# A hybrid encoder layer: the product with w_pg as seven block products in two more passes of the w_out stage, y written unnormalised and scaled once at the end

## The chip, the core and the metric

One core of a Trainium2 chip runs the whole program. The metric is the device time of one execution in microseconds (us). Names used below: TensorE (PE) multiplies, VectorE (DVE), ScalarE (ACT) and GpSimd (POOL) work on the elements, SyncE (SP) and the queues of ACT and POOL start DMAs. Every engine works through its own list of instructions in order and waits on semaphores.

## The reference, cut to what matters

The layer takes 1024 prompt tokens and 32 sample tokens, 1056 in all. After attention and a state-space branch, `mixed` has 2048 features, and what the change touches is the end:

```
h = h + mixed @ w_out                       # w_out 2048 x 2048
e = rmsnorm(pe @ w_pe) * g_pe
h = h + e * sigmoid(h @ w_pg)               # w_pg 2048 x 2048
y = rmsnorm(h) * g_final
```

## The kernel before, in words

All products are in float32, made of three passes over rounded parts: a high part of the weight by a high and by a low part of the activations, and a low part of the weight by the high part. ScalarE makes high parts (a cast), VectorE makes low parts (a subtraction). Activations stand transposed: features on the partitions, tokens in the free dimension.

`stage_mix` computes h = x + mixed @ w_out. It works on pairs of output row tiles (256 features of h, 8 pairs) and splits a product of two by two blocks into seven block products instead of eight: the two blocks of the output are the two row tiles of a pair, the contraction is cut in two halves of 512, and the tokens are cut in two halves of 528. Each of the seven products has its own left factor (a block of weights or a sum of them, `sums`, made by VectorE) and its own right side (a block of activations or a sum of them, held split in `t_act`, one of seven "sides"). One product is 4 tiles of 128 in the contraction, 3 passes, 2 groups of 264 tokens: 24 matmuls (`product`, L2779). The seven sides for 1024 features of `mixed` fill the buffer, so the stage makes two passes over the 8 pairs: in the first (p = 0 to 7, "opening") the parts of the result go to a scratch tensor `cT`, in the second (p = 8 to 15) they are loaded again (`load_part`), the products of the other 1024 features are added, then x (`residual`), and h goes to `hT` (`store_h`, on POOL's queue). p counts pairs and r or j the seven products in one; ScalarE and VectorE have their steps laid out by hand by p and j: `high` and `low` split the factor of the product three ahead.

Between the passes all seven sides are exchanged while the last pair of the first pass still runs: `reload_side(s)` on POOL waits until the last product on side s is done and starts a DMA of 1 MB, ScalarE casts it (`high_side`, L2793) and VectorE subtracts (`low_side`, L2907). Sides 1, 2, 4 and 6 are sums of blocks. They are prepared in the first pass as "rides": POOL loads four row tiles (`load` in `move_rides`, L2701), VectorE forms the sums (`subtract_rides`, L2912 to L2915), POOL stores them to `tS` (L2705) and waits for the landing, four times in all (r = 0 to 3).

`stage_output` follows. It computes h @ w_pg directly, with no block trick, in two parts: tokens 0 to 511 and tokens 512 to 1055. The split h of one part (16 row tiles) is held in SBUF (`h_hi`, `h_lo`), and for each of 16 output tiles w_pg is loaded and split (`Weights`, VectorE alone, L141 and L146) and multiplied: 48 matmuls of 512 tokens in part 0, 96 of 272 in part 1 (L3193). ScalarE takes the sigmoid out of PSUM, VectorE multiplies it by the scaled e and adds h (`gate`; GpSimd rebuilds h as the sum of its parts, `rejoin`), TensorE transposes the result of the tile before (`turn`, L3181), ScalarE squares it with a running sum (`squares`, L3247) and VectorE writes it times g_final to `y_tok` (`fill`, L3323). At the end of each part `tail` takes the square root and the reciprocal, ScalarE scales two and VectorE two or three token tiles (L3256, L3345), and they are stored. The stores of part 0 run beside part 1.

## Time and profile before

| | us |
|---|---|
| median of 3 runs (lowest to highest) | 2371.38 (2370.35 to 2373.61) |
| the profiled execution, its own time | 2371.48 |
| its span, first to last instruction | 2369.7 |
| TensorE busy | 2201.0 (93%) |
| VectorE busy | 1614.8 (68%) |
| ScalarE busy | 905.7 (38%) |
| moved by DMA | 416 MB, 176 GB/s over the span |

Times in rows are counted from the start of the span. The profiled execution's own time is 1.8 us above its span. Busy time of TensorE comes from modelled ends of matmuls, so distances between starts are the better measure. The stages that the change touches lie at the end: the first pass of `stage_mix` from about 1608 us, its second pass to 1941 us, `stage_output` to the end.

### The profile page before, as it was taken

To read this page: it belongs to the slowest core of one execution; us is meant where nothing else is said; L and a number is where in the kernel's file an instruction comes from. 1 tells how busy PE (TensorE), PEld (TensorE's weight loads), DVE (VectorE), ACT (ScalarE), POOL (GpSimd) and SP (SyncE) were. 2 spreads that over 40 slices of the span, in tenths; PEclk is the share of its full clock that TensorE was granted. 3 is DMA by queue.
4 is the path that set the end of the run, shared out by engine and by line. 5 is a ranking of instruction groups with operands and counts; after the bars stand their busy time and mean duration, and the time that the engine had idled before them with its cause. 6 is when DMAs were issued, how large, how long until landed. Compare 5 with 4: busy or idle time off the path is not lost. (4 is left out here: it accounts for less than half of the span.)

```text
span 2369.7 us, 44123 instructions
## 1 busy us (share of the span) xinstructions
PE 2201.0 (93%) x16355; PEld 2109.5 (89%) x16355; DVE 1614.8 (68%) x2941; ACT 905.7 (38%) x1843; POOL 315.3 (13%) x412
## 2 busy tenths in 40 slices
PE   3999999999999999999889978978999999999995
PEld 3999999999899999999868867978999988889995
DVE  6778767667786888887446656767656666667663
ACT  6442333333533333334466646233343331113112
POOL 0011000000011211121153410000101211111110
PEclk7999999999999999999989989999999999999997
DMA  8484444444557888886377645463654665345332
GB/s 246 139 269 112 140 121 145 138 128 145 196 184 212 228 229 226 219 231 183 113 226 239 201 161 195 127 218 131 211 204 165 218 233 170 113 124 188 103 99 98
DMA packets 360527, 416.14 MB, mean 176 GB/s; under 512 B 75744, under 2 KB 294472, under 8 KB 352992
## 3 DMA queue, kind: packets, MB, share of 16 engines
q1 hardware_dynamic: 306096, 263.34, 37.8%
q0 software_dynamic: 28224, 106.10, 13.1%
q10 hardware_dynamic: 26032, 44.35, 5.7%
q8 instruction: 112, 1.84, 0.3%
q14 instruction: 63, 0.52, 0.1%
HBM read 265.68 MB, written 139.35 MB: 171 GB/s over the span
## 5 line engine op out<-in xcount | busy, mean ns | idle before, releaser
L767 PE MATMUL acc<-t_act,w_hi 128*128 128x264 f32 x5376 | 887.2, 287 | 10.2 <-DVE zb L1329 7.7
L767 PEld LDWEIGHTS acc<-t_act,w_hi 128*128 128x128 f32 x5376 | 748.2, 189 | 16.7 <-issue 15.4
L767 PE MATMUL acc<-t_act,w_lo 128*128 128x264 f32 x2688 | 548.2, 285 | 0.0
L767 PEld LDWEIGHTS acc<-t_act,w_lo 128*128 128x128 f32 x2688 | 417.3, 189 | 0.0
L2779 PE MATMUL m_acc<-m_t_act,m_hi 128*128 128x264 f32 x1792 | 295.5, 287 | 15.6 <-ACT m_acc L2822 9.7
L1322 DVE TENSOR_TENSOR w_lo<-w_raw_f,w_hi 128x512 fp32r<-128x512 f32 x288 | 197.8, 687 | 138.4 <-ACT w_hi L977 138.1
L977 ACT CAST w_hi<-w_raw_f 128x512 fp32r<-128x512 f32 x288 | 178.1, 618 | 264.7 <-PE acc L767 244.6
L2779 PEld LDWEIGHTS m_acc<-m_t_act,m_hi 128*128 128x128 f32 x1792 | 252.4, 191 | 16.5 <-issue 15.7
L3193 PE MATMUL post_acc<-h_hi,w_post_hi 128*128 128x272 f32 (+1 forms) x768 | 211.0, 329 | 5.8 <-PEq L2583 2.9
L3193 PE MATMUL post_acc<-h_hi,w_post_lo 128*128 128x272 f32 (+1 forms) x768 | 208.2, 325 | 0.0
L3193 PE MATMUL post_acc<-h_lo,w_post_hi 128*128 128x272 f32 (+1 forms) x768 | 208.1, 325 | 0.0
L2779 PE MATMUL m_acc<-m_t_act,m_lo 128*128 128x264 f32 x896 | 184.8, 288 | 0.0
L3193 PEld LDWEIGHTS post_acc<-h_hi,w_post_hi 128*128 128x128 f32 x768 | 129.4, 190 | 17.8 <-DVE h_lo L3294 3.3
L2779 PEld LDWEIGHTS m_acc<-m_t_act,m_lo 128*128 128x128 f32 x896 | 141.1, 191 | 0.0
L3193 PEld LDWEIGHTS post_acc<-h_lo,w_post_hi 128*128 128x128 f32 x768 | 129.8, 190 | 10.9
L3193 PEld LDWEIGHTS post_acc<-h_hi,w_post_lo 128*128 128x128 f32 x768 | 129.0, 190 | 11.5
L2953 DVE TENSOR_TENSOR m_lo<-m_raw,m_hi 128x512 fp32r<-128x512 f32 x96 | 66.0, 688 | 57.9 <-ACT m_hi L2806 57.9
L3247 ACT ACTIVATE junk<-y_ps 128x128 f32<-128x128 f32 (+1 forms) x144 | 37.2, 275 | 172.7 <-PE y_ps L3181 172.7
L3308 DVE TENSOR_TENSOR h<-h,gate_sig 128x512 f32<-128x512 f32 (+1 forms) x32 | 22.7, 709 | 107.3 <-ACT gate_sig L3240 107.3
L661 POOL DMA_DIRECT2D zT<-zb x80 | 43.3, 542 | 339.8 <-DVE zb L1338 145.0
L3143 POOL TENSOR_TENSOR total<-h_hi,h_lo 128x512 f32 (+3 forms) x32 | 50.0, 1564 | 286.2 <-DVE h L3311 275.9
L2806 ACT CAST m_hi<-m_raw 128x512 fp32r<-128x512 f32 x96 | 59.2, 620 | 64.0 <-PE m_acc L2779 60.7
(435 smaller groups left out, 3619.5 us busy)
## 6 DMA issues: line engine op xcount, KB each, us to landing
w_raw_f<-in_w_in_dram SPq DMA_DIRECT2D x96, 512.0 KB, 4.1
w_raw<-in_w_pg_dram SPq DMA_DIRECT2D x64, 512.0 KB, 4.7
cT<-zb SPq DMA_DIRECT2D x22, 1056.0 KB, 4.3
zb<-cT POOLq DMA_DIRECT2D x88, 264.0 KB, 6.0
zT<-zb POOLq DMA_DIRECT2D x80, 264.0 KB, 3.9
m_raw<-in_w_out_dram SPq DMA_DIRECT2D x32, 512.0 KB, 5.5
eT<-e_out ACTq DMA_DIRECT2D x16, 528.0 KB, 3.1
m_x_res<-xT SPq DMA_DIRECT2D x8, 1056.0 KB, 6.3
```

What stands on the lines that cost most here:

```text
L661: pool.dma_start(d["zT"][row:row + P, tok:tok + HN], zb[b][:, i]).then_inc(z_put[i], 16)
L767: mm = pe.matmul(out[:, c, 0:QN], w[:, k, :], t_act[:, SIDE[r], x, k, c * QN:(c + 1) * QN], start=(opens and k == 0 and m == 0), stop=(k = ...
L977: nc.scalar.copy(w_hi[n % RING_W][:], factor(p, r)).then_inc(hi_done, 1)
L1322: TT_(w_lo[n % RING_W][:], factor(n // 7, n % 7), w_hi[n % RING_W][:].bitcast(F32), ALU.subtract) \
L2779: mm = pe.matmul(out[:, c, 0:QN], w[:, k, :], t_act[:, MSIDE[r], x, k, c * QN:(c + 1) * QN], start=(opens and k == 0 and m == 0), stop=(k ...
L2806: nc.scalar.copy(w_hi[n % RING_W][:], factor(p, r)).then_inc(hi_done, 1)
L2953: TT_(w_lo[n % RING_W][:], factor(n // 7, n % 7), w_hi[n % RING_W][:].bitcast(F32), ALU.subtract) \
L3143: nc.gpsimd.tensor_tensor(total[b][:, 0:WIDTH[part]], row(hi, part, m).bitcast(F32), row(lo, part, m).bitcast(F32), ALU.add).then_inc(tota ...
L3193: mm = pe.matmul(acc[b][:, c, 0:width], w[:, k, :], a[:, k, start:start + width], start=(k == 0 and n == 0), stop=(k == KD - 1 and n == 2))
L3247: s = nc.scalar.activation(junk[0:rows, t], tr_ps[b][0:rows, t * P:(t + 1) * P], ACT.Square, accum_out=ssq[0:rows, t, bass.ds(m, 1)])
L3308: nc.vector.tensor_tensor(h2[b][:, 0:w], h2[b][:, 0:w], sig[b][:, 0:w], ALU.mult).then_inc(e_gated, 1)
```

## The change

`stage_output` is gone. `stage_mix` now makes four passes over 8 pairs, p = 0 to 31. Passes 0 and 1 (p below 16) are as before. Passes 2 and 3 (p = 16 to 31) do h @ w_pg with the same seven products: pass 2 opens on h's features 0 to 1023 and stores parts to `cT`, pass 3 adds the features 1024 to 2047. There are three exchanges of the seven sides instead of one (before p = 8, 16 and 24). The rides of the second exchange are loaded, summed and stored during p = 11 to 15, on POOL's queue between `store_h` and `load_part`, their sums by VectorE at j = 6; those of the third during p = 17 to 20, at j = 2. Side 0 of the second exchange is asked for ahead of the last ride's store, sides 1 to 6 behind it.

In pass 2 e is loaded, scaled by g_pe and its own 1/rms (`scale_e`, two instructions of 1056 tokens at j = 5) and stored again. In pass 3 each pair is gated: ScalarE takes the sigmoid of the four quarters, VectorE multiplies by e and adds h (`gate`, eight instructions a pair), TensorE transposes the pair before in five groups (`turn`, 18 transposes a pair, two features tiles of nine token tiles), ScalarE squares, VectorE fills `y_st` with y times g_final, not yet divided by its rms. Six of the eight pairs of y go to a scratch tensor `yS` (1.18 MB each) since SBUF has no room beside the sides; they are loaded back when the sides are no longer used (`y_back`, 7.1 MB in two DMAs). Then all nine token tiles are scaled (five by VectorE, four by ScalarE) and stored, 8.65 MB, from the queues of SP and ACT. x_res is double buffered. The prefetch of w_pg's first tile at the start of the stage is gone too.

The diff, cut to its core (what is removed in whole is `stage_output`, `prefetch`, and the handing over of buffers):

```diff
+def mix_opens(p):
+    return p // NPM % 2 == 0
 def mix_count(p):
     return 16 * (p - NPM + 1)
 def mix_pair(p):
-    return (p + KEPT) % NPM if p < NPM else p - NPM
+    return (p + KEPT) % NPM if mix_opens(p) else p % NPM
...
+            def load_residual(p):
+                if p >= GATE:
+                    put_landed(p - 2 * NPM)
+                sp.dma_start(slots(x_res[p % 2]), rows_of("xT" if p < GATE else "hT", p)).then_inc(x_loaded, 16)
...
+            for p in range(4 * NPM):
+                if mix_opens(p) and 1 <= p % NPM <= NPM - KEPT:
+                    if p == 2 * NPM + 1:
+                        for i in range(4):
+                            sp.wait_ge(z_got[i], GOT + got_count(2 * NPM - 1))
+                    sp.wait_ge(added, p - p // (2 * NPM) * NPM)
                     sp.dma_start(d["cT"][mix_pair(p - 1)], zb[(p - 1) % 2][:]).then_inc(z_stored[(p - 1) % 2], 16)
                 load_w(p + 1, 1)
                 if p == 2:
                     sp.wait_ge(t_ready, 7)
+                    load_residual(NPM)
+                    load_residual(NPM + 1)
+                    with nc.allow_non_contiguous_dma("per-feature columns of the gain"):
+                        sp.dma_start(g_pe[:], d["g_pe"][0].rearrange("(k p) -> p k", p=P)).then_inc(gains_loaded, 16)
+                    sp.dma_start(g_half[1][:], d["g_final"].unsqueeze(0)[:, D_MODEL // 2:]
+                                 .to_broadcast([P, D_MODEL // 2])).then_inc(g_loaded, 16)
+                if NPM + 2 <= p < 2 * NPM:
+                    sp.wait_ge(h_added, done_count(p - 2, 3))
+                    load_residual(p)
+                if 2 * NPM <= p < GATE:
+                    sp.wait_ge(e_put, 16 * (p - 2 * NPM))
+                    load_e(p)
+                if p == 2 * NPM + 2:
+                    sp.wait_ge(h_added, done_count(2 * NPM - 1, 3))
+                    load_residual(GATE)
+                    load_residual(GATE + 1)
+                if p >= GATE + 2:
+                    sp.wait_ge(turned, fill_at(p - 2, 4) + 1)
+                    load_residual(p)
+                    sp.wait_ge(y_filled, fill_at(p - 2, 4) + 1)
+                    sp.dma_start(d["yS"][p - 2 - GATE], y_st.rearrange("p t c -> p (t c)")).then_inc(y_put, 16)
+                if p == GATE:
+                    sp.wait_ge(e_put, 16 * NPM)
+                    load_e(p)
+                    sp.dma_start(g_half[0], d["g_final"].unsqueeze(0)[:, 0:D_MODEL // 2]
+                                 .to_broadcast([P, D_MODEL // 2])).then_inc(g_loaded, 16)
+                if p > GATE:
+                    sp.wait_ge(h_added, done_count(p - 1, 3))
+                    load_e(p)
                 load_w(p + 2, 0)
+                if 2 * NPM <= p < GATE:
+                    sp.wait_ge(e_scaled, p - 2 * NPM + 1)
+                    sp.dma_start(rows_of("eT", p), slots(e_res)).then_inc(e_put, 16)
+            sp.wait_ge(y_put, 16 * (NPM - 2))
+            for k, r in ((0, 1), (3, 4)):
+                sp.wait_ge(prod_done, 7 * last + r + 1)
+                sp.dma_start(y_all[:, k:k + 3].rearrange("p k t c -> p k (t c)"),
+                             d["yS"][k:k + 3].rearrange("k p x -> p k x")).then_inc(y_back, 16)
...
+                if p == 2 * NPM - 1:
+                    reload_side(2, 0)
+                if 1 <= r <= NRIDE:
+                    store_ride(2, r - 1)
+                    ride_landed(2, r - 1)
+                if 0 <= r < NRIDE:
+                    load_ride(2, r)
+            for s in range(1, 7):
+                reload_side(2, s)
+            store_h(2 * NPM - 1)
+            for r in range(NRIDE):
+                load_ride(3, r)
+                store_ride(3, r)
+                ride_landed(3, r)
             for s in range(7):
-                pool.wait_ge(sides_moved[s], RELOADED[s])
+                reload_side(3, s)
+            for p in range(GATE + KEPT, 4 * NPM):
...
+            def turn(p, f):
+                at = fill_at(p, f)
+                pe.wait_ge(h_added, done_count(p, 2 if f < 2 else 3))
+                if at >= 2:
+                    pe.wait_ge(y_filled, at - 1)
+                    pe.wait_ge(squared, at - 1)
+                x = x_res[p % 2].rearrange("p (m h) t -> p m (h t)", m=2)
+                for a, t in enumerate(FILLS[f]):
+                    rows = tile_rows(t)
+                    for m in range(2):
+                        tr = pe.transpose(oth[0:rows, at % 2, (2 * a + m) * P:(2 * a + m + 1) * P],
+                                          x[:, m, t * P:t * P + rows], ident[:])
+                tr.then_inc(turned, 1)
...
+            for p in range(4 * NPM):
                 for r in range(7):
+                    if p > GATE and r >= 3:
+                        turn(p - 1, r - 3)
+                    if p > GATE + 1 and r == 0:
+                        turn(p - 2, 4)
                     product(p, r)
+            turn(last - 1, 4)
+            for f in range(5):
+                turn(last, f)
         @block.scalar
...
+            def scale_e(p):
+                dve.wait_ge(e_loaded, 16 * (p - 2 * NPM + 1))
+                dve.wait_ge(gains_loaded, 16)
+                for m in range(2):
+                    e, k = e_res[:, 2 * m:2 * m + 2].rearrange("p h t -> p (h t)"), 2 * (p - 2 * NPM) + m
+                    s = nc.vector.scalar_tensor_tensor(e, e, g_pe[:, k:k + 1], G["e_rstd"][:], ALU.mult, ALU.mult)
+                s.then_inc(e_scaled, 1)
+            def gate(p, n):
+                i, done = DONE[n]
+                dve.wait_ge(*((sig_done, 3 * (p - GATE) + n + 1) if n < 3 else (done, p + 1)))
+                dve.wait_ge(e_loaded, 16 * (p - 2 * NPM + 1))
+                link(TT_(zb[p % 2][:, i], zb[p % 2][:, i], e_res[:, i], ALU.mult))
+                dve.wait_ge(x_loaded, 16 * seed_count(p))
+                TT_(x_res[p % 2][:, i], zb[p % 2][:, i], x_res[p % 2][:, i], ALU.add).then_inc(h_added, 1)
+            def fill(p, f):
+                at = fill_at(p, f)
+                dve.wait_ge(squared, at + 1)
+                if at == 0:
+                    dve.wait_ge(g_loaded, 32)
+                    link(nc.vector.memset(y_st[:, TT], 0.0))
+                if f == 0 and GATE < p < last - 1:
+                    dve.wait_ge(y_put, 16 * (p - GATE))
+                home, pair, tiles = y_home(p), p - GATE, FILLS[f]
+                g = g_half[pair // 4][:, pair % 4 * 2 * P:(pair % 4 + 1) * 2 * P]
+                bank = oth[:, at % 2].rearrange("p (a c) -> p a c", a=2)
+                if tiles[-1] < TT:
+                    s = TT_(home[:, tiles[0]:tiles[-1] + 1], bank[:, 0:len(tiles)],
+                            g.unsqueeze(1).to_broadcast([P, len(tiles), 2 * P]), ALU.mult)
+                else:
+                    TT_(home[:, tiles[0]], bank[:, 0], g, ALU.mult)
+                    s = TT_(home[0:T_SAMPLE, TT], bank[0:T_SAMPLE, 1], g[0:T_SAMPLE], ALU.mult)
+                s.then_inc(y_filled, 1)
...
+                    for c, first, slot in ((1, 1, 2), (2, NPM + 3, 6), (3, 2 * NPM + 1, 2)):
+                        if first <= p < first + NRIDE and j == slot:
+                            subtract_rides(c, p - first)
+                    for c in range(1, 4):
+                        for s in range(7):
+                            if 7 * p + j == 7 * (c * NPM - 1) + s + 4:
+                                low_side(7 * c + s, s)
+                    if NPM <= p < 2 * NPM and j >= 5:
                         residual(p, j - 5)
+                    if NPM < p <= 2 * NPM and j < 2:
                         residual(p - 1, j + 2)
+                    if 2 * NPM <= p < GATE and j == 5:
+                        scale_e(p)
+                    if p > GATE and j < 2:
+                        gate(p - 1, j + 1)
+                    if p > GATE and j == 1:
+                        gate(p - 1, 3)
+                    if p > GATE + 1 and j < 2:
+                        fill(p - 2, j + 3)
+                    if p > GATE and j >= 4:
+                        fill(p - 1, j - 4)
+                    if p >= GATE and j == 6:
+                        gate(p, 0)
+            gate(last, 1)
+            fill(last - 1, 3)
+            gate(last, 2)
+            fill(last - 1, 4)
+            gate(last, 3)
+            for f in range(5):
+                fill(last, f)
```

## Rows read from the trace of the kernel before

**Rows 1.** Windows: each engine's busy time (instructions), granted clock, DMA share, GB/s.
```profile
core 0: us, PE busy (x) PEld busy (x) DVE busy (x) ACT busy (x) POOL busy (x), PEclk, DMA share, GB/s
1752.65:1787.64 34.99, 29.80 (x240) 29.25 (x239) 27.54 (x27) 23.94 (x27) 4.42 (x7) 1.00 0.71 262
1787.64:1941.25 153.61, 153.60 (x1248) 153.39 (x1248) 97.92 (x150) 50.78 (x89) 28.55 (x53) 0.99 0.59 207
1941.25:1954.37 13.12, 7.37 (x25) 5.58 (x25) 7.15 (x12) 4.97 (x9) 3.34 (x5) 0.87 0.91 297
1954.37:2142.30 187.93, 187.73 (x858) 153.31 (x859) 123.14 (x144) 36.76 (x154) 24.66 (x16) 0.99 0.47 138
2158.88:2341.71 182.83, 182.81 (x1463) 182.42 (x1461) 107.07 (x128) 29.16 (x164) 21.47 (x14) 1.00 0.36 104
2341.71:2369.70 27.99, 0.77 (x5) 0.48 (x5) 6.50 (x10) 7.48 (x15) 1.93 (x3) 0.56 0.41 159
```

**Rows 2.** Chain of waits, output stage: start, us, what.
```profile
1979.32 11.15 PE post_acc L3193 x48
...
2172.30 12.04 PE post_acc L3193 x96
2184.35 0.55 PE y_ps L3181 x5
```

**Rows 3.** Timeline of ScalarE, pass 0: start, us, instruction, [idle before <-releaser].
```profile
1732.09 0.58 ACT L2822 COPY m_acc<-m_acc 128x528 f32<-128x528 f32 x1 [1.81 <-PE m_acc L2779]
1752.65 0.58 ACT L2822 COPY m_acc<-m_acc 128x528 f32<-128x528 f32 x1 [1.82 <-PE m_acc L2779]
```

**Rows 4.** Timeline of VectorE, pass 1: the read of the third product.
```profile
1806.96 0.71 DVE L2960 TENSOR_TENSOR m_zb<-m_acc,m_zb 128x528 f32<-128x528 f32 x1 [1.08 <-PE m_acc L2779]
...
1888.72 0.71 DVE L2960 TENSOR_TENSOR m_zb<-m_acc,m_zb 128x528 f32<-128x528 f32 x1 [1.07 <-PE m_acc L2779]
1909.16 0.71 DVE L2960 TENSOR_TENSOR m_zb<-m_acc,m_zb 128x528 f32<-128x528 f32 x1 [1.08 <-PE m_acc L2779]
```

**Rows 5.** Timeline of ScalarE and of TensorE at the exchange of sides.
```profile
1761.61 1.96 ACT L2793 CAST m_t_act<-m_t_act 128x2112 fp32r<-128x2112 f32 x1 [1.96 <-DMA m_t_act<-mixT]
...
1787.64 0.73 PE L2779 MATMUL m_acc<-m_t_act,m_hi 128*128 128x264 f32 x4 [4.05 <-DVE m_zb L2960]
1789.63 1.08 PE L2779 MATMUL m_acc<-m_t_act,m_hi 128*128 128x264 f32 x4
```

**Rows 6.** Groups from 1750 us on: busy us, mean ns of one.
```profile
L2953 DVE TENSOR_TENSOR m_lo<-m_raw,m_hi 128x512 fp32r<-128x512 f32 x51 | 35.1, 688 | 37.1 <-ACT m_hi L2806 37.1
L3303 DVE SCALAR_TENSOR_TENSOR h<-side,g_pe_s,e_rstd 128x512 f32<-128x512 f32 (+1 forms) x32 | 24.1, 753 | 0.0
L2988 DVE TENSOR_TENSOR m_zb<-m_zb,m_x_res 128x528 f32<-128x528 f32 x32 | 22.3, 701 | 0.0
L3323 DVE TENSOR_TENSOR y_tok<-y_ps,g_bc 128x512 f32 (+1 forms) x32 | 22.1, 692 | 38.7 <-ACT junk L3247 36.4 <-DMA out_dram<-y_tok 2.4
L2907 DVE TENSOR_TENSOR m_t_act<-m_t_act 128x2112 fp32r<-128x2112 f32 x7 | 16.5, 2351 | 0.0
L3256 ACT ACTIVATE y_tok<-y_tok,rstd_y 128x2048 f32<-128x2048 f32 x4 | 8.0, 2008 | 1.4 <-ACT y_tok L3256 0.9 <-DVE rstd_y L3341 0.5
```

**Rows 7.** Timeline of POOL in one pair of pass 1.
```profile
1885.64 0.54 POOL L2722 DMA_DIRECT2D hT<-m_zb  x1 [1.85 <-DVE m_zb L2988]
1886.17 1.60 POOL L2732 DMA_DIRECT2D m_zb<-cT  x3
1892.10 0.54 POOL L2732 DMA_DIRECT2D m_zb<-cT  x1 [4.33 <-DMA hT<-m_zb]
```

**Rows 8.** DMA issues of 1600 to 1952 us: KB each, median us from issue to landing.
```profile
m_raw<-in_w_out_dram SPq DMA_DIRECT2D x29, 512.0 KB, 5.5
m_x_res<-xT SPq DMA_DIRECT2D x8, 1056.0 KB, 6.3
m_ride<-mixT POOLq DMA_DIRECT2D x8, 528.0 KB, 4.7
tS<-m_ride POOLq DMA_DIRECT2D x16, 264.0 KB, 5.5
```

**Rows 9.** The end, 2341 to 2369.7 us in 40 slices of 0.72 us: what DMA moved.
```profile
GB/s 0 0 0 0 0 0 0 0 0 0 0 0 0 183 365 411 491 377 365 388 502 388 365 502 411 365 434 228 308 103 23 0 0 0 0 0 0 0 0 0
```

**Rows 10.** Chain of waits, the end.
```profile
2344.00 0.78 PE y_ps L3181 x5
...
2347.94 1.30 DVE y_tok L3345
```

639 lines of the change are left out of this document (211 added, 428 removed).

## The prediction

> **What bounds the kernel now.** I read the windows first. In each of the long stretches TensorE is busy all the time (153.60 of 153.61, 182.81 of 182.83 us) at a granted clock of 0.99 or 1.00; VectorE has 98 of 154 and 107 of 183 us [rows 1]. So a stretch costs what its matmuls cost, and between the stretches stand the exchange of sides (34.99), the change of stage (13.12) and the end (27.99). The chain of waits says the same: tiles of matmuls with a transpose between [rows 2]. I replace all from the last product of w_out, at 1941.25, to the end at 2369.70: 428.5 us, of which the output stage takes 400.5 up to its last matmul at 2341.71, and the end 28.0 [rows 1].
>
> **The matmuls, removed and added.** Removed are 400.5 us. Added are two passes of 8 pairs. A pair took 20.56 in pass 0 (1732.09 to 1752.65) [rows 3] and 20.44 in pass 1 (1888.72 to 1909.16) [rows 4], that is 2.92 a product. 8 x 20.56 + 8 x 20.44 = 328.0. The direct form spent 16 tiles of about 11.15 and 16 of 12.04 [rows 2] = 371 in matmuls alone, so the block trick is worth 43 us before anything else is paid. The change of stage and the gap between the parts, some 12 us, go as well; what follows them is below.
>
> **The transposes.** They stay 144. Five cost 0.55 on TensorE [rows 2], 0.11 each; 18 a pair are 2.0. Seven pairs less the last group stand between products: 13.8. The others are in the end.
>
> **Steady passes.** In pass 2 VectorE has 11 splits and sums (11 x 0.69), two reads of PSUM (1.4), the joining of parts (about 2) and the scaling of e: 1056 tokens at the 0.753 of about 528 [rows 6] make 1.5, two of them 3.0. That is 14 of 20.6, in four pairs 2.8 more for a ride, so nothing. In pass 3 it has 7.6 for splits and sums, 4 reads of 0.70, 8 gate instructions of 0.70 and fills worth 4.2 x 0.69, together 18.9 [rows 6] of 22.4 us a pair. The cover is 3.5 us a pair, and VectorE also waits in it: for the load of w, whose request now stands behind a gate and a fill in VectorE's order (1.4 later) and lands 5.5 after it [rows 8], with 5.5 MB a pair to move instead of 4.3; for e, asked for only when the pair before is gated, in one buffer. Behind that waiting VectorE queue TensorE's next factor and the reading of PSUM. I take 3 us for the pass, with 0 and 24 as bounds (see the rivals).
>
> **The third exchange (before p = 24)** is like the one of now. There the 16 products between the reads at 1752.65 [rows 3] and 1806.96 [rows 4] took 54.3, where 16 x 2.92 = 46.7: it cost 7.6. TensorE waited 4.05 for VectorE's read [rows 5], since seven subtractions of 2.351 [rows 6] stand in VectorE's list ahead of it; and after the wait four matmuls took 1.08 in place of 0.73 or less [rows 5], half clock for a while. The scaling of e for p = 23 falls into the middle of this list, 3.0 more: 10.6, and 7.6 if it is hidden. [...]
>
> **The second exchange (before p = 16).** VectorE's list has the same seven subtractions and four residual adds (+0.6 against now). But the order on POOL is new. Side 0 is asked for after h of p = 14 is stored, which in a pair of now is at 1885.64 [rows 7], 5.7 after the pair's start (1888.72 less three products = 1879.96), instead of at the end of the first product, 2.9. Sides 1 to 6 wait for the last ride: 0.8 for side 0's issue, four ride stores (2.2) and their landing, 5.5 [rows 8], so they start at 14 at the earliest where now side 1 goes at 6. ScalarE waited for side 0 until 1761.61 even now [rows 5]; here its casts of sides 1 to 6 come 3 to 10 us later than now, and behind each cast queues the splitting of the next factors. I take 15 (7.6 + 0.6 + 7); the bounds are 8 and 21.
>
> **The rides of the second exchange.** In pass 0 nothing else was in POOL's list; here they stand behind h's stores and the loads of parts. POOL is through with its fourth part 12.7 into the pair, after waiting 4.33 for the landing of h [rows 7]. Then the ride's stores (three more issues, 1.6), their landing 5.5, the next load 0.6 + 4.7 [rows 8], four adds of 0.70 on VectorE: 27.9. VectorE reaches the adds at about 19 and stands still in between; TensorE needs what comes behind them (a residual, a sum, a split) at 20.44 + 3 x 2.92 = 29.2, so they must end by 27.2. The first of these rides is 0.7 late. The lag feeds itself: h is complete 4.2 after the adds, then 0.5, 1.6 + 4.3 + 0.5 for the parts [rows 7], 1.6 + 5.5 + 0.6 + 4.7 [rows 8] and 2.8, a loop of 26.3 against a pair of 20.4, so up to 5.9 more at each of the other two: 12.5. Against it: the load of x (landing in 6.3 [rows 8]), beside which h lands now, is past by then, and each landing may be 1 us shorter, which takes the loop to 21 and the whole to 0. I take 4.
>
> **The end.** T is the last product's end. Now T is 2341.71, scaling starts 6.2 later, at 2347.94 [rows 10]. After: three gates, the last group of pair 30 and five of pair 31 through two banks, each transposed, squared and filled in turn, then root and reciprocal, about T + 9.5. But the six reloaded pairs must be there too. The last of them is stored about 8 us into the last pair, lands near 13 (T is 22.4 on this scale), and then 7.08 MB have to come at what the queues gave in the 13 full slices of now, 402 GB/s on average [rows 9]: 17.6, with 2 of latency T + 10.5. Either is the cover of the other, so I take T + 11. The first tile is scaled 1.3 later [rows 10]; ScalarE's four take 2.0 each [rows 6] and are not last. 8.65 MB must be written where now 4.46 are, part 0's having gone beside matmuls: 8.65 / 402 GB/s = 21.5, with the start T + 35. From the last slice with traffic to the end of the span lie 6.5 us [rows 9] and stay: T + 42, against T + 28 now. So the end gives back 14. Bounds are 38 (reload hidden, scaling from T + 9, some GB/s more) and 48 (reload 3 late, 360 GB/s). [...]
>
> **The sum.** 1941.25 + 4 (rides) + 15 (second exchange) + 10.6 (third) + 328.0 + 13.8 (transposes) + 3 (pass 3) + 42 (end) = 2357.6 of span. The profiled execution took 2371.48 at a span of 2369.70, 1.8 more: 2359.4, 12 below its own time. Its time is 0.1 from the median of 2371.38, so I predict 2359. The missing prefetch and the fixed loads at p = 2 I cost at nothing: VectorE and the DMA queues have a third of their time free there [rows 1].
>
> **The rivals.**
> - *All preparations hide.* Rides 0, second exchange 8.2, third 7.6, pass 3 at 0, end 38: 1941.25 + 8.2 + 7.6 + 328.0 + 13.8 + 38 + 1.8 = 2339. For it: POOL and the DMA queues are idle for half a pair [rows 7]. Against: VectorE's list at an exchange, which alone makes 7.6.
> - *POOL's list decides in p = 12 to 16.* The loop of 26.3 runs as the medians say (12.5) and the sides come late (21): 14.5 more than mine, 2374. For it: the waits on POOL are in series. Against: the medians of landing are of busier moments.
> - *VectorE sets pass 3; the change is slower.* Place: VectorE's list from p = 24 on, 18.9 us of work and the waits for w, e and the linked gate instructions. Once these waits are over 3.5 a pair, each further us goes to TensorE in every pair. At 3 us a pair it is 24 in place of 3: 2380. For it: the gates, fills and squares come in bursts beside a factor to split every 2.9 us, and the transposes wait for two banks. Against: splits are three products ahead.
> - *It does not save the eighth.* The products would have to be slower than 2.92 for other reasons; an eighth more would be 47 us and 2406. The code is the same and its cost repeats within 0.6% between passes [rows 3, 4], so I give it no share.
>
> **How the numbers follow.** Mine (2348 to 2368) has 0.42, all hidden 0.17, POOL's list 0.18, VectorE in pass 3 0.23. A measurement of this kernel tells about 0.2%, 4.7 us, from no change. Faster (below 2366.6): 0.40 + 0.17 + 0.03 = 0.60. Within 0.2% (to 2376.1): 0.02 + 0.12 + 0.03 = 0.17. Slower: 0.03 + 0.20 = 0.23. The range 2341 to 2386 leaves out the far half of the first rival and the worst of the last, under 2 in 10. Mine alone is 2348 to 2368.
>
> **What would show it.** Pairs of pass 2 at 20.5 and of pass 3 at 22.4 from read to read; over 23.5 is the third rival. VectorE idle at j = 6 in p = 12 to 14 and ended by a DMA to m_ride: near 3 us is mine, 8 and rising is the second. The 16 products around p = 16 some 15 above 46.7, around p = 24 10.6 (plus transposes). From the last product to the end 42, with 8.65 MB at about 400 GB/s. I am wrong if pass 3's pairs are longer, or if the end passes 48.

## The result and the profile after

The changed kernel takes 2405.67 us (median of 4 runs, 2403.11 to 2406.05), the kernel before beside it 2371.76 (4 runs, 2370.35 to 2373.61): ratio 1.0141 with a 95% interval of 1.0128 to 1.0153. It is 34 us slower, where I predicted 2359, 12 us faster, and a range that ended at 2386. Both the direction and the size were wrong.

The profiled execution took 2403.11 us at a span of 2401.4. My sum had a span of 2357.6, so 43.8 us have to be found. First the windows of the changed kernel, read as in [rows 1]: the second exchange, what follows it, pass 3 and the end.

```profile
core 0: us, PE busy (x) PEld busy (x) DVE busy (x) ACT busy (x) POOL busy (x), PEclk, DMA share, GB/s
1941.25:1968.00 26.75, 14.45 (x95) 14.02 (x94) 13.01 (x18) 4.73 (x6) 5.87 (x11) 0.82 0.63 224
1968.00:2025.00 57.00, 51.32 (x388) 50.62 (x389) 46.32 (x55) 27.28 (x35) 8.78 (x16) 0.93 0.80 293
2194.00:2343.90 149.90, 132.56 (x1019) 131.53 (x1018) 95.80 (x160) 65.69 (x183) 10.75 (x20) 0.93 0.53 183
2363.90:2401.40 37.50, 3.91 (x20) 2.55 (x18) 13.99 (x21) 14.29 (x27) 0.00 (x0) 0.55 0.84 344
```

The third line is the one to look at. Where the stretches of before had TensorE busy all the time at 0.99 or 1.00, pass 3 leaves it idle for 17.3 of 149.9 us and grants 0.93; VectorE, at 96 us of 150, is not full. So this is a wait and not work.

The best ruler is ScalarE's copy of each pair's product 0. It comes once a pair, and from one to the next a pair takes the time below (worked out from the timeline, as the 20.56 of [rows 3]; the number is that of the pair that ends the step). "Even" is the length with nothing in the way: 20.5 in passes 0 to 2, and 20.44 + 18 transposes (2.0) = 22.5 in pass 3.

```
pair     10-13   14     15     16     17     18,19  20     21-23  24     25     26     27     28     29     30     31
after    20.44   28.57  26.86  45.19  20.70  20.56  23.04  20.56  26.08  26.59  22.47  27.71  29.37  27.70  27.38  27.30
even     20.5    20.5   20.5   20.5   20.5   20.5   20.5   20.5   20.5   20.5   22.5   22.5   22.5   22.5   22.5   22.5
```

By this the 43.8 are: rides in pairs 14 and 15, 8.1 + 6.4 = 14.5 where I took 4 (+10.5); the second exchange, 45.19 + 20.70 - 41.0 = 24.9 where I took 15 (+9.9); pair 20, 2.5 where I took 0; the third exchange, 26.08 + 26.59 - 41.0 = 11.7 for 10.6 (+1.1); pass 3, 27.3 where I took 3 (+24.3); the end, 37.5 for 42 (-4.5). They add to 43.8. (Of the 27.3 the five pairs 27 to 31 show 27.1 against 22.47; the rest is rounding.) The seven-product pairs themselves are as worked out: 20.44 and 20.56 wherever nothing is in the way.

**Pass 3.** The chain of waits (start, us, what) of one pair. `m_acc` are the products, `m_oth` the transposes; "issue" is time for which the profile names no wait:

```profile
2238.68 0.44 PE m_oth L2940 x4
2239.12 2.92 PE m_acc L2925 x24
2242.04 0.44 PE m_oth L2940 x4
2242.48 2.92 PE m_acc L2925 x24
2245.40 4.04 issue
2249.44 1.09 PE m_oth L2940 x4
2250.53 5.14 PE m_acc L2925 x24
2255.66 0.44 PE m_oth L2940 x4
```

TensorE stands for 4.04 us ahead of a group of transposes, then four transposes take 1.09 in place of 0.44 and the next product 5.14 in place of 2.92. Together 6.9 us, which is pair 28's 29.37 against 22.47. The same stretches before and behind the pause, with the granted clock in the third column from the end:

```profile
2242.04:2245.40 3.36, 3.36 (x28) 3.15 (x26) 1.91 (x3) 1.36 (x5) 0.00 (x0) 1.00 1.03 423
2249.44:2255.66 6.22, 6.22 (x30) 6.22 (x31) 2.32 (x4) 1.05 (x5) 0.00 (x0) 0.52 0.16 58
```

TensorE ran at a granted clock of 1.00 until it stopped, and at 0.52 on average over the 6.22 us behind the pause. Over the five pairs 27 to 31 the pauses are 17.3 and the slow matmuls behind them 9.8. Which wait it is, the timelines of VectorE, ScalarE and SP tell (start, us, instruction, idle before and what ended it):

```profile
2248.60 0.42 DVE L3231 TENSOR_TENSOR m_y_st<-m_oth,e_rstd 128x256 f32<-128x256 f32 x1 [4.61 <-DMA yS<-m_y_st]
```
```profile
2247.96 0.60 ACT L2978 COPY m_acc<-m_zb 128x528 f32<-128x528 f32 x1 [4.52 <-DMA m_zb<-cT]
```
```profile
2235.28 0.37 SPq L2742 DMA_DIRECT2D m_x_res<-hT  x1
2238.32 0.34 SPq L2780 DMA_DIRECT2D yS<-m_y_st  x1
2238.71 0.49 SPq L2745 DMA_DIRECT2D m_e_res<-eT  x1
```

There is one buffer `y_st`. `fill` of a pair's first group must wait until y of the pair before has landed in `yS`; that store is issued at 2238.32, behind the load of h and ahead of the load of e, and VectorE goes on at 2248.60. The transposes need the PSUM bank which that fill empties, so TensorE stops. (Groups of transposes use two banks in turn, so the third group waits for the first fill.) At the same moment ScalarE waits for a part from `cT`. Two waits end within a microsecond of each other; the trace alone doesn't tell which of them costs the time. The totals of the waits from 2190 to 2345 us (us in total, times, longest) and the DMA table from 2205 on (KB each, median us to landing):

```profile
DVE m_y_st L3231 <- DMA yS<-m_y_st: 20.2, 5, 4.6
```
```profile
ACT m_acc L2978 <- DMA m_zb<-cT: 21.8, 5, 4.5
```
```profile
m_x_res<-hT SPq DMA_DIRECT2D x6, 1056.0 KB, 8.5
yS<-m_y_st SPq DMA_DIRECT2D x5, 1152.0 KB, 9.6
m_zb<-cT POOLq DMA_DIRECT2D x19, 264.0 KB, 8.5
```

A part of 264 KB takes 8.5 us from POOL's queue, as long as four times as much from SP's. That landings on POOL's queue depend on what SP's is asked for, experiment 2 shows: nothing but SP's order changes there, and these parts land in 3.2.

**The rides.** VectorE's first add of each of the last three rides, p = 12 to 14, and POOL between the first two ([rows 7] and [rows 8] are the rows of before):

```profile
1886.95 0.71 DVE L3119 TENSOR_TENSOR m_ride<-m_ride 128x528 f32<-128x528 f32 x1 [5.75 <-DMA m_ride<-hT]
...
1915.13 0.71 DVE L3119 TENSOR_TENSOR m_ride<-m_ride 128x528 f32<-128x528 f32 x1 [5.49 <-DMA m_ride<-hT]
...
1944.38 0.71 DVE L3119 TENSOR_TENSOR m_ride<-m_ride 128x528 f32<-128x528 f32 x1 [6.66 <-DMA m_ride<-hT]
```
```profile
1894.98 1.60 POOL L2857 DMA_DIRECT2D m_zb<-cT  x3
1901.09 0.54 POOL L2857 DMA_DIRECT2D m_zb<-cT  x1 [4.51 <-DMA hT<-m_zb]
1901.62 2.14 POOL L2825 DMA_DIRECT2D tS<-m_ride  x4
1909.36 1.13 POOL L2816 DMA_DIRECT2D m_ride<-hT  x2 [5.60 <-issue]
```

The loop runs in 28.2 and 29.2 us, through three landings in series: h's stores, the ride's stores, the ride's loads.

**The second exchange.** ScalarE and POOL:

```profile
1962.70 1.95 ACT L2960 CAST m_t_act<-m_t_act 128x2112 fp32r<-128x2112 f32 x1 [11.12 <-DMA m_t_act<-hT]
```
```profile
1953.97 2.13 POOL L2825 DMA_DIRECT2D tS<-m_ride  x4
1966.65 1.07 POOL L2837 DMA_DIRECT2D m_t_act<-tS  x2 [10.54 <-DMA tS<-m_ride]
```

The last ride's stores leave POOL at 1956.1, and sides 1 to 6 are asked for 10.5 us later, when they have landed beside the 1 MB load of side 0. I had taken 5.5 for that landing, from quieter moments [rows 8].

**The end.** The chain of waits, and the slices of 0.94 us from 2364 to 2401.4:

```profile
2354.22 2.94 PE m_acc L2925 x24
2357.18 18.84 DMA m_y_all<-yS
2376.05 2.01 ACT m_y_out L3100
```
```profile
GB/s 434 414 414 444 444 394 444 434 414 424 227 30 0 0 0 280 421 421 421 421 421 421 421 421 421 421 421 421 421 421 421 421 421 421 421 403 228 280 70 0
```

The last product ends at T = 2363.9. Scaling starts 12.2 later (mine 11), when the six reloaded pairs are there, and the end is T + 37.5 (mine 42). The writing runs at 421 GB/s over 19 slices, where I had taken 402 from the kernel before (the 13 full slices of [rows 9] have a mean of 413). But it is not done earlier than I said: the last slice with traffic ends near T + 36.5 (mine 35). What is shorter is the time from there to the end of the span, one slice of 0.94 us, where the kernel before had 6.5 and I kept them. Before, part of the last stores left on POOL's queue, now all leave on those of SP and ACT (KB each, median us to landing, before from 2341 us on, then after):

```profile
out_dram<-y_tok POOLq DMA_DIRECT2D x2, 1024.0 KB, 8.3
```
```profile
out_dram<-m_y_out SPq DMA_DIRECT2D x4, 1024.0 KB, 11.2
```

Whether the queue makes the difference no run shows.

### The profile page after: what moved, and what is told of

Same layout as the page of the kernel before. It is cut to its first block and busy times, and to the rows that moved or that the text cites. A ratio compares the mean times of both kernels' runs of the same rounds, so it can differ in the third digit from the quotient of the medians.

```text
span 2401.4 us, 44661 instructions
## 1 busy us (share of the span) xinstructions
PE 2181.3 (91%) x16739; PEld 2121.7 (88%) x16739; DVE 1655.4 (69%) x3049; ACT 1001.1 (42%) x1862; POOL 307.8 (13%) x459
## 5 line engine op out<-in xcount | busy, mean ns | idle before, releaser
L2925 PE MATMUL m_acc<-m_t_act,m_hi 128*128 128x264 f32 x3584 | 605.5, 292 | 53.3 <-DVE m_lo L3160 11.2
L2925 PEld LDWEIGHTS m_acc<-m_t_act,m_hi 128*128 128x128 f32 x3584 | 514.7, 195 | 57.5 <-issue 38.1
L2925 PE MATMUL m_acc<-m_t_act,m_lo 128*128 128x264 f32 x1792 | 373.9, 291 | 0.0
L2925 PEld LDWEIGHTS m_acc<-m_t_act,m_lo 128*128 128x128 f32 x1792 | 286.8, 195 | 0.0
L3160 DVE TENSOR_TENSOR m_lo<-m_raw,m_hi 128x512 fp32r<-128x512 f32 x192 | 131.7, 686 | 95.3 <-ACT m_hi L2973 95.3
L2973 ACT CAST m_hi<-m_raw 128x512 fp32r<-128x512 f32 x192 | 118.1, 619 | 144.7 <-PE m_acc L2925 117.0
L2246 DVE CUSTOM_DVE_ANT_0 prob<-score,negc_bc 128x128 f32<-128x128 f32 (+8 forms) x72 | 53.4, 750 | 30.5 <-PE score L2019 29.2
L2270 DVE TENSOR_TENSOR pt_lo<-turned,pt_hi 128x512 fp32r<-128x512 f32 (+2 forms) x112 | 52.8, 507 | 27.3 <-ACT pt_hi L2162 25.4
L2151 ACT ACTIVATE prob<-prob,stat 128x128 f32<-128x128 f32 (+8 forms) x72 | 56.1, 781 | 21.8 <-DVE stat L2246 14.9
L2960 ACT CAST m_t_act<-m_t_act 128x2112 fp32r<-128x2112 f32 x23 | 45.1, 1962 | 26.8 <-DMA m_t_act<-hT 16.7
L3114 DVE TENSOR_TENSOR m_t_act<-m_t_act 128x2112 fp32r<-128x2112 f32 x23 | 54.0, 2350 | 0.0
```

The source lines that it names most:

```text
L2151: e = nc.scalar.activation(prob[s % 4][:, col:col + width], prob[s % 4][:, col:col + width], ACT.Exp, scale=-1.0, bias=stat[b][:, n, 0:1], ...
L2246: z = nc.vector.tensor_tensor_reduce(out=prob[s % 4][:, col:col + width], in0=score[b][:, col:col + width], in1=negc[hb][:, row:row + widt ...
L2270: c = nc.vector.tensor_tensor(out, src, hi.bitcast(F32), ALU.subtract)
L2925: mm = pe.matmul(out[:, c, 0:QN], w[:, k, :], t_act[:, MSIDE[r], x, k, c * QN:(c + 1) * QN], start=(opens and k == 0 and m == 0), stop=(k ...
L2960: nc.scalar.copy(t_act[:, MSIDE[s], 0], raw).then_inc(t_high, 1)
L2973: nc.scalar.copy(w_hi[n % RING_W][:], factor(p, r)).then_inc(hi_done, 1)
```

## The experiments

All are compared with the kernel before, run beside them on the same chip. Kernels with no interval are single runs. The kernel before took 2371.2 to 2371.7 us beside each of them, so gains over the changed kernel are counted from its 2405.67. Pair lengths are given as above; the texts written ahead of experiments 3 and 5 name a pair by its start, so their pairs 13 and 14 are 14 and 15 here.

**1. The store of y in two halves** (e1_y_split). Part a (5 token tiles) is stored where it was, part b (4) behind the loads of w; the first fill waits for part b of the pair before, the third for part a.

```diff
-                    sp.dma_start(d["yS"][p - 2 - GATE], y_st.rearrange("p t c -> p (t c)")).then_inc(y_put, 16)
+                    sp.dma_start(d["yS"][p - 2 - GATE][:, 0:Y_CUT], y_st[:, 0:5].rearrange("p t c -> p (t c)")) \
+                        .then_inc(y_put, 16)
...
                 load_w(p + 2, 0)
+                if GATE < p < last - 0 and p - 1 - GATE < NPM - 2:
+                    sp.wait_ge(y_filled, fill_at(p - 1, 1) + 1)
+                    sp.dma_start(d["yS"][p - 1 - GATE][:, Y_CUT:], y_st[:, 5:YT].rearrange("p t c -> p (t c)")) \
+                        .then_inc(y_put_a, 16)
```

> The store of a pair's y to scratch is cut in two: token tiles 5 to 8 are stored at the end of the pair in which they are filled, tiles 0 to 4 where the whole store stood; the first fill waits for the first part alone, the third for the second. Theory (one y buffer: in the changed kernel the first fill of five pairs waits 4 to 5 us for the landing of the store, and TensorE's transpose behind it): pairs of the last pass go from 27.6 to 22.5 us, in all 5 x 5.2 = 26 less, 2380. Rival (the DMA queues or VectorE's list are simply full in the last pass, 5.5 MB and 19 us of work a pair): the pairs stay above 26, 2400 to 2406, with the wait moved to e, to w or to the parts loaded from cT. Between: the part that ScalarE waits for lands no earlier, a rest of 1.7 a pair, 2388.

Measured: 2379.15 (10 runs, 2374.48 to 2382.11), ratio 1.003 (1.002 to 1.004). Pairs 26 to 31: 22.42, 22.97, 23.01, 22.90, 26.13, 23.11; the rides' pairs stay (14: 27.50, 15: 28.76, 16: 43.94). Pass 3 loses 5.8 in place of 27.1, so the wait for `y_st` makes 21 of its 27 us. By the medians the kernel gains 26.5, by the two profiled executions 24.1; of what pass 3 doesn't account for, 1.9 lie in the third exchange and 1.6 behind the last pair. Of the 5.8 that are left 3.7 are pair 30, where TensorE stops once for 1.93 us and then runs slow for 1.7. ScalarE's wait for parts stays:

```profile
ACT m_acc L2985 <- DMA m_zb<-cT: 17.0, 5, 4.7
```

17.0 in place of 21.8, and yet the pairs are short. That wait has slack; it stood in the trace of the changed kernel with more microseconds than the one that mattered.

**2. SP's order alone: y stored before h is loaded** (e2_y_first).

```diff
                 if p >= GATE + 2:
+                    sp.wait_ge(y_filled, fill_at(p - 2, 4) + 1)
+                    sp.dma_start(d["yS"][p - 2 - GATE], y_st.rearrange("p t c -> p (t c)")).then_inc(y_put, 16)
                     sp.wait_ge(turned, fill_at(p - 2, 4) + 1)
                     load_residual(p)
-                    sp.wait_ge(y_filled, fill_at(p - 2, 4) + 1)
-                    sp.dma_start(d["yS"][p - 2 - GATE], y_st.rearrange("p t c -> p (t c)")).then_inc(y_put, 16)
```

> Only the order of two DMAs is swapped on SyncE's queue: the store of y goes ahead of the load of h for the same pair. Theory of the one buffer: the store still starts at the same moment, 8 us into the pair, and the fill still waits, less only by what the 1.1 MB ahead of it cost in landing (9.5 to perhaps 6): pairs of 27.6 become 24 to 26. Rival (the queues are full): the bytes are the same, pairs stay at 27.6. If the landing is all latency: 27.6 too.

Measured: 2386.03 (one run); pairs 26 to 31 at 22.46, 22.82, 22.97, 22.71, 22.79, 22.62, better than expected, though the total gains 19.6, less than the first experiment's: pair 20 is 26.83 here and the end is 2.7 longer than in the changed kernel. Its DMA table and VectorE's and ScalarE's waits, in order:

```profile
m_zb<-cT POOLq DMA_DIRECT2D x23, 264.0 KB, 3.2
yS<-m_y_st SPq DMA_DIRECT2D x5, 1152.0 KB, 6.3
m_x_res<-hT SPq DMA_DIRECT2D x5, 1056.0 KB, 9.0
```
```profile
DVE m_y_st L3231 <- DMA yS<-m_y_st: 3.5, 5, 0.9
```
```profile
ACT m_acc L2978 <- DMA m_zb<-cT: 7.6, 6, 1.9
```

The store lands in 6.3 in place of 9.6 and the parts in 3.2 in place of 8.5, with the same bytes moved. One megabyte asked for just ahead (h, not needed for most of a pair) was the 3.3 us that the store lacked. So both experiments point at the same wait: the single buffer made the store's landing critical, and the load queued ahead of it made it too long.

**3. The rides' sums three products further on** (e3_rides_late): VectorE adds them at p = 12 to 15, j = 2, in place of p = 11 to 14, j = 6.

```diff
-                    for c, first, slot in ((1, 1, 2), (2, NPM + 3, 6), (3, 2 * NPM + 1, 2)):
+                    for c, first, slot in ((1, 1, 2), (2, NPM + 4, 2), (3, 2 * NPM + 1, 2)):
```

> VectorE forms the sums of the second exchange's rides at the third step of the next pair (p = 12 to 15) instead of the last step of the same pair. Theory (VectorE stands 5.5 to 6.7 us at the old place until the ride has landed, and the loop through POOL's list is 28 us long, so that pairs 13 and 14 last 28.6 and 26.9): both become 20.4, 14.5 us less; the second exchange, 45.2 between the first products of p = 15 and 16, begins with POOL 6 us earlier and goes to 36 to 40: 2382 to 2387 in all. Rival (the ride's 2.2 MB a pair crowd out the loads that ScalarE waits for): pairs 13 and 14 stay over 25.

Measured: 2380.35 (9 runs), ratio 1.0035 (1.0024 to 1.0046), 25.3 below the changed kernel (in the two profiles pairs 14 to 17 are 23.4 shorter). Pairs 14 and 15 are 20.55 and 20.56, 16 and 17 are 35.70 and 21.11. The exchange costs 15.8: my own term of 15 holds when the rides are in time. The other 9 us of pair 16 came down the loop of the rides. Their loop of 28 didn't need to be shortened; it needed a place in VectorE's list at which nothing behind it is due.

**4. No rides at the second exchange** (e4_no_rides).

```diff
-                if 1 <= r <= NRIDE:
-                    store_ride(2, r - 1)
-                    ride_landed(2, r - 1)
-                if 0 <= r < NRIDE:
-                    load_ride(2, r)
```

> Leaves out the rides of the second exchange, their loads, sums and stores (its sides 1, 2, 4 and 6 are read from what the first exchange left). Theory: pairs 12 to 15 at 20.4, and since sides 1 to 6 need not wait for the last ride's landing, the second exchange is like the first, 20.4 + 7.6 = 28 to 30 between the first products of p = 15 and 16 or a little later, against 45.2: 30 us less than the changed kernel, 2375. Rival (the second exchange is long since VectorE has the residual adds and the seven subtractions): it stays above 40.

Measured: 2371.08 (one run). Pairs 16 and 17 are 25.90 and 22.31: the exchange costs 7.2 with the sides there in time, which is the 7.6 of before, VectorE's seven subtractions. Of the 24.9 that it cost after the change 7 are this list, 9 the rides' lateness (experiment 3), and 8.6 come with the rides even when they are in time. The last ride's landing ahead of the sides is 5 of these (experiment 10). In experiment 10 POOL asks for side 0 6.9 us after the copy that starts p = 15, here 3.3 us after it; this fits the 3.6 that remain, but no run isolates it.

**5. On POOL, a ride's stores ahead of h's** (e5_rides_first).

```diff
+                if 1 <= r <= NRIDE:
+                    store_ride(2, r - 1)
                 if p > NPM:
                     store_h(p - 1)
...
                 if 1 <= r <= NRIDE:
-                    store_ride(2, r - 1)
                     ride_landed(2, r - 1)
```

> Only POOL's list in the second pass is reordered: the stores of the ride before are issued ahead of the stores of h, not behind the loads of parts; VectorE's step stays where it was. Theory (the loop through POOL's list is 28 us since the ride's stores stand behind h's last quarter, its landing and the parts): store, landing and the next load now lie beside it, so pairs 13 and 14 go from 28.6 and 26.9 to 20.5, and the last ride lands before side 1 is asked for, so the second exchange loses 7 instead of 24.9 us. Together 32 less, like the kernel without rides: 2373. Rival (the rides' 2.2 MB a pair cost by themselves, which leaving them out hid): between 2380 and 2395.

Measured: 2388.93 (4 runs, 2384.49 to 2392.51), ratio 1.0073 (1.0053 to 1.0092): 16.7 gained, half of what was expected. Pairs 16 and 17 fall to 33.48 and 22.00, an exchange of 14.5 where I had expected 7, and 13 to 15 are 21.54, 26.98, 24.35: the loop now runs in 25 us, still more than a pair. The rival had the range right, but the rides' bytes by themselves are not the cause: experiment 3 moves the same bytes and has pairs of 20.55. From 1860 to 1960 us:

```profile
ACT m_acc L2979 <- DMA m_zb<-cT: 28.8, 3, 11.5
```
```profile
tS<-m_ride POOLq DMA_DIRECT2D x16, 264.0 KB, 3.0
hT<-m_zb POOLq DMA_DIRECT2D x16, 264.0 KB, 6.3
```

Of the changed kernel the same table has 2.7 for h's stores, and ScalarE waits 24.7 us for parts, 10.3 at most. With the rides' stores (and their wait for VectorE's sums) ahead, h is stored later and lands later, and the next parts wait for it. From 1862 to 1945 us TensorE waited 5.9 us in the changed kernel for a factor that VectorE splits behind a ride, and 3.4 for ScalarE's copy of a part; here only the second is left, and it is 6.6. The wait went from the rides to the parts, in the same list.

**6. e scaled in passes 1 and 2 instead of 2 alone** (e6_e_early).

```diff
+        E_AT = {9: 0, 10: 1, 11: 2, 17: 3, 18: 4, 19: 5, 20: 6, 21: 7}
...
-                if 2 * NPM <= p < GATE:
-                    sp.wait_ge(e_put, 16 * (p - 2 * NPM))
-                    load_e(p)
+                if p in E_AT:
+                    sp.wait_ge(e_put, 16 * E_AT[p])
+                    load_e(E_AT[p])
```

> The loads, scalings and stores of e are spread over the pairs 9 to 11 and 17 to 21 in place of 16 to 23, so none is near an exchange. Theory: the third exchange, 11.7 us over two bare pairs, loses the 2.6 of the scaling in VectorE's list and goes to 7 to 9; the second is unchanged at 24.9, since it waits for the sides; 3 us less, 2402. Rival (VectorE's list does not set the third exchange, the landing of the sides does): unchanged at 11.7.

Measured: 2407.24 (one run). The third exchange goes from 11.7 to 22.86 + 26.01 - 41.0 = 7.9: the scaling that falls into VectorE's list there did cost 3.8. But pairs 10 to 13 are 21.45, 24.16, 24.29, 21.65, 9.6 us lost in pass 1, and pairs 14 and 15 are 2.8 longer than in the changed kernel. 2 MB more a pair pass beside the loads of parts and x there (from 1800 to 1885 us e's load lands in 12.9 us, and a part in 7.8 where the changed kernel has 6.0). Expected were 2402; it is no faster than the changed kernel.

**7. Experiments 1, 5 and 6 together, and the first reload of y earlier** (e7_all). The reload waits for its three stored pairs in place of all six:

```diff
-            sp.wait_ge(y_put, 16 * (NPM - 2))
             for k, r in ((0, 1), (3, 4)):
+                sp.wait_ge(y_put, 16 * (k + 3))
+                sp.wait_ge(y_put_a, 16 * (k + 3))
                 sp.wait_ge(prod_done, 7 * last + r + 1)
```

> The cut store of y, the reordered rides, the early e, and the first reload of y asked for as soon as its three pairs have landed, all together. If the waits are independent: 2405.7 - 24 (y) - 32 (rides and second exchange) - 3 (e) - 1 (reload; the statistics are ready at the same time) = 2346, faster than the kernel before by 1.1%. If the DMA queues are what is left: 2355 to 2365, with the pairs of the last pass over 23.5 and waits for w or e in them.

Measured: 2369.36 (12 runs, 2366.25 to 2373.97), ratio 0.9992 (0.9983 to 1.0002), 23 above the expectation. Pairs 11 to 16 are 22.80, 24.23, 23.89, 26.22, 23.32, 33.66 and pair 20 is 28.32. The parts of 5 and 6 that lose in pass 1 lose here too. The expectation was written before 5 and 6 had run, and took 32 and 3 for them. With what they measured (16.7 gained, 1.6 lost) the same sum is 2363, and 6 stay open; pair 20 alone is 5 longer than in experiment 1.

**8. Experiments 1 and 3 together, and the first reload of y earlier** (e8_two_cures); part a of y now goes ahead of the load of h.

> The cut store of y (its second part ahead of the load of h), VectorE's sums of the second exchange's rides at the third step of the next pair, and the first reload of y asked for when its own three pairs have landed; e and POOL's list are as in the changed kernel. If the two waits are independent: 2405.7 - 26 - 25 - 1 = 2353 to 2356, faster than the kernel before by 0.7%. If time saved in one place comes back as contention in another, as with the early e: 2362 to 2370.

Measured: 2354.76 (5 runs, 2353.81 to 2358.14), ratio 0.9935 (0.9921 to 0.9948), as expected: the two losses add. Pass 3 is even:

```profile
2145.54:2295.36 149.82, 148.44 (x1214) 148.32 (x1215) 117.50 (x191) 76.24 (x208) 12.91 (x24) 0.98 0.61 211
2160.53:2295.36 134.83, 134.83 (x1118) 134.68 (x1117) 105.14 (x175) 71.09 (x199) 12.36 (x23) 1.00 0.66 226
```

The first line begins within the third exchange; the second holds pairs 26 to 31 alone, and in it TensorE is busy all the time at 1.00, with VectorE at 105.1 of 134.8. VectorE, which my third rival held for the bound, is not one even at 78%. All of pass 3's pairs are 22.46 to 22.49, 20.44 and 18 transposes. Both halves of the y store land in 4.8 and 4.0:

```profile
yS<-m_y_st SPq DMA_DIRECT2D x5, 640.0 KB, 4.8
yS<-m_y_st SPq DMA_DIRECT2D x5, 512.0 KB, 4.0
```

The earlier first reload brought nothing: from the last pair's copy to the end of the span pass 57.4 us, 56.8 in the changed kernel, for scaling waits for the second reload (19.6 us from issue to landing).

**9 and 10. The last ride straight from SBUF** (e9_direct_ride, e10_direct_only). On top of 8, the last ride is not stored: each of its four sides takes three quarters from `tS` and the fourth from the ride buffer, and POOL waits for the four sides before it loads the next ride. In 9 the sums of the third exchange's rides also move from j = 2 to j = 4; 10 leaves them at 2.

```diff
+                if c == 2 and s in ride_at_:
+                    pool.wait_ge(sides_moved[s], reloaded(s, 1) + 16 * (NRIDE - 1))
+                    pool.wait_ge(ridden, 2 * NRIDE)
+                    pool.wait_ge(prod_done, 7 * (c * NPM - 1) + s + 1)
+                    pool.dma_start(plain(s)[:, 0:3], d["tS"][s][:, 0:3]).then_inc(sides_moved[s], 16)
+                    pool.dma_start(plain(s)[:, 3], ride[:, ride_at_[s]]).then_inc(sides_moved[s], 16)
+                    return
...
-                    for c, first, slot in ((1, 1, 2), (2, NPM + 4, 2), (3, 2 * NPM + 1, 2)):
+                    for c, first, slot in ((1, 1, 2), (2, NPM + 4, 2), (3, 2 * NPM + 1, 4)):    # 9 only
```

> As the kernel with the two cures, but the last ride of the second exchange is not stored to scratch: sides 1, 2, 4 and 6 take three quarters from scratch and the last quarter straight from the ride's buffer, so POOL need not wait for that landing before it asks for side 1; and the third exchange's rides are summed two steps later (at the fifth). Theory (side 1 was asked for some 8 us late for the landing alone): the second exchange loses 8 in place of 15.7 over two pairs, and the pair of 23.1 in pass 2 becomes 20.6: 10 less than the two cures, 2344 to 2346. Rival (VectorE's list of seven subtractions and four adds sets it once the rides are out of the way): 15.7 stays, 2352.

> The kernel with the direct last ride, but the third exchange's rides are summed at the third step as before. Theory (the direct ride took 4.7 us off the second exchange, 52.0 against 56.7 over two pairs, and the later sums lost it again in the pairs 18 to 21): pairs 18 and 19 at 20.6, the pair of about 25 at p = 20 stays, the second exchange stays at 52; 2350. Rival (the direct ride itself delays what follows, by h stored late): pairs 18 to 21 stay long, 2355 to 2358.

Measured: 9 took 2358.07 (5 runs), ratio 0.9946 (0.9932 to 0.996); 10 took 2348.49 (5 runs, 2346.02 to 2354.06), ratio 0.9909 (0.9893 to 0.9924). The second exchange costs 29.60 + 22.41 - 41.0 = 11.0 and 30.51 + 21.31 - 41.0 = 10.8, where 8 had 15.7: the direct way is worth 5, where 8 had been expected for experiment 9. But in 9 pairs 18 to 21 are 22.29, 21.79, 25.15, 24.30, where 10 has 20.56 for the first two and 20.44 for pair 21. From 1975 to 2045 us VectorE waits in 9 and in 10, in this order, for:

```profile
DVE m_raw L3159 <- DMA m_raw<-in_w_pg_dram: 11.5, 3, 4.9
```
```profile
DVE m_ride L3136 <- DMA m_ride<-hT: 8.6, 2, 6.7
DVE m_lo L3177 <- ACT m_hi L2990: 6.0, 10, 1.5
DVE m_raw L3159 <- DMA m_raw<-in_w_pg_dram: 3.4, 2, 3.0
```

The move that helped at the second exchange costs 7.5 us in pairs 18 to 21 (93.5 for 86.1), and 9.6 by the medians. That it makes the loads of w late is what the rows show; by which order on SP it does so I didn't try.

**11. The two first loads of h for pass 3 at p = 21 instead of 18** (e11_residual_late), on top of 10.

```diff
-                if p == 2 * NPM + 2:
+                if p == 2 * NPM + 5:
                     sp.wait_ge(h_added, done_count(2 * NPM - 1, 3))
                     load_residual(GATE)
                     load_residual(GATE + 1)
```

> As the one before, and the two loads of h that the last pass needs first, 2.2 MB, are asked for at p = 21 instead of p = 18, behind the last ride. Theory (the long pair at p = 20, 23 to 27 us in every kernel with rides in pass 2, is VectorE waiting for a ride that lands late beside these 2.2 MB and the traffic of e): pair 20 goes to 20.6 to 22; 2346 to 2349. Rival (e's own loads and stores fill the queues): 25 stays.

Measured: 2346.66 (4 runs, 2340.77 to 2348.38), ratio 0.9897 (0.9882 to 0.9913). Pair 20 is 20.57 where 10 had 24.50: there VectorE waited 6.7 us for a ride's load and TensorE 2.4 behind it, and with 2 MB of h out of the way VectorE waits 2.0 for one and TensorE not at all. By the medians it is 1.8 us better than 10, less than the 3.9 of the pair, and the ranges of the two overlap, so the gain over 10 isn't shown by the times. Over the kernel before it is: 25 us, and 59 against the change as made.

## Why the prediction was wrong

- **The terms of the sum that held.** The pairs of seven products (20.44 and 20.56), the transposes (2.0 a pair, 22.47 in all in experiment 8), VectorE's list at the second exchange (7.2 without rides, 8.2 predicted with the residual adds), the third exchange (11.7 for 10.6, of which experiment 6 took 3.8 away with e, for which I had 3.0), and the second exchange's 15 when the rides are in time (15.8 in experiment 3).
- **Steady passes, the step that failed: "I take 3 us for the pass, with 0 and 24 as bounds".** I listed VectorE's work against the pair (18.9 of 22.4) and the waits for w and e, and bounded the rest by my third rival. The wait that cost 27 is not in this list: `y_st` is one buffer, `fill(p, 0)` waits for the landing of the store of the pair before, and that store starts only when the last fill is done, at the end of the third product of the pair after. What I should have worked out is a window. The last fill ends at 2238.3, and the third group of transposes, which needs the next pair's first fill (0.8), is due at 2245.4: 6.3 us. The store of 1.18 MB lands in 6.3 in experiment 2, which just fits; but in the change it stands behind 1.08 MB of h. By an estimate from the rows of before it would have been 8.9: the 6.3 of [rows 8] for one such load, and 1.08 MB more at 413 GB/s, the mean of the 13 full slices of [rows 9], 2.6. That is too long by 2.6 in each of five pairs, 13 in all and far more than 3. The measured median is 9.6. The window too could be had in advance from the order in the diff: the last fill ends just ahead of the first group of transposes (r = 3), and up to the third group stand two products and two groups, 2 x 2.92 + 2 x 0.44 = 6.7.
- **The clock behind a pause.** Each stop of 3.1 to 4.0 us brought 1.7 to 2.9 us of slow matmuls, at a granted clock of 0.52 to 0.67 over the four transposes and the product behind it; 9.8 of the 27.1 us of pass 3. For the "half clock" of the four matmuls of 1.08 us in [rows 5] the trace of before has 0.50, from 1789.63 to 1790.71 us. Not every pause has such a price, and the price does not follow the length of the pause: the 1.93 us of experiment 1 cost 1.7, as did 3.1 to 3.5 in four pairs of the change, the 4.04 cost 2.9, and a pause of 0.31 us in experiment 2 brought none, four transposes in 0.63 and then 24 matmuls in 2.92. I counted slow matmuls for the two exchanges, and not for a wait that comes in each pair.
- **The rides: "I take 4".** I had the loop at 26.3 and its price at 12.5, and then took a third of it, on the argument that landings may be 1 us shorter in a quieter moment. They were not: the three of the loop took 4.5, 5.6 and 4.6 us the first time and 5.5, 4.7 and 5.5 the second, for 4.3, 5.5 and 4.7. With the issues, four stores and two loads that take 2.1 and 1.1 where I had 1.6 and 0.6, the loop was 28.2 and 29.2. The measured price is 14.5 in pairs 14 and 15, and 9 more in pair 16, which I had not added at all: the last ride's lateness goes on into the sides. Experiment 3 removes both. A loop that is longer than the pair has no cover, and the doubt about its size belongs in the range, not in the value.
- **The second exchange: 15, with 8 and 21 as bounds.** Measured 24.9, outside. It is 7 + 5 + 3.6 + 9: the list; the last ride's landing (10.5 us, not 5.5, beside side 0's load that was asked for just ahead of it); a rest that no run isolates; and the rides' lateness.
- **The end: 42, and it was 37.5.** The term that was mis-sized is the 6.5 us from the last traffic to the end of the span, which I let stay: they measured 0.94. The traffic itself ends 1.5 later than I said, at T + 36.5, of which 1.2 are the start of scaling, set by the reload as predicted. (My T + 35 is 1.2 more than its parts, 11 + 1.3 + 21.5 = 33.8.) The 421 GB/s of the 19 slices did not shorten the writing, for the slices at its two ends have less: 8.65 MB take some 22.2 us for 21.5. Experiment 1 starts scaling at T + 11.0, when the statistics are there, so these alone are no 9.5 either. No run shows the 360 GB/s of my upper bound: the full slices have 365 to 502 in the kernel before, 394 to 444 in the reload of the changed kernel and 421 in its writing. The 2 us of latency in my reload is in no row either; in the trace of before the loads of 4 to 16 KB to `d_bc`, `c_blk` and `b_blk` land in 1.9 to 2.2 us (medians).
- **The rivals.** "POOL's list decides" was right in its mechanism, at 20.4 more than mine (10.5 + 9.9) and not 14.5. "VectorE sets pass 3" had the right place and sign and the wrong cause: at 117.5 us of 149.8 VectorE leaves the pass even (experiment 8). The losses at both places came together, which my cases, taken as one or the other, gave no share: with the prices I gave them it would have been 2359 + 14.5 + 21 = 2395. The rival with no share, that the eighth is not saved, has 2406, and the measurement is 2405.67; that is chance, for the products took their 2.92 wherever nothing stood in the way.

What the change is worth without its waits: experiment 8 is 0.65% below the kernel before, experiment 11 is 1.0%. So the seven-product form does pay, as the sum said, and what turned it round were two places where a landing stands in series with work: one buffer too few, and one list too long.

## What to carry to other kernels

For each buffer that is stored and used again, work out the window between the last write and the next first write, and compare it with the landing of that store behind everything that is asked for just ahead of it (here 9.6 us behind 1.08 MB of h, 6.3 without); where it is too short, storing it in two parts or asking for it ahead of loads that nobody is waiting for was enough here, without a second buffer (which was not tried). Where a chain of landings comes out longer than the period it has to fit in, take the loop's own number and move its consumer to a later place; don't count on shorter landings. Of two waits that end together, the longer one in the table may be the harmless one: take the one away and look.
